# VectorE's gating work of a pair of token tiles laid out over other steps of the loops

**Profiler page.** How to read it: one execution, slowest core, us unless ns; L and a number is a source line. 1 busy time by engine, 2 the same in 40 slices (tenths; PEclk the granted TensorE clock), 3 DMA queues, 4 the chain that set the end, 5 groups by cost and what they waited for, 6 DMA issues and landing times.

```text
span 1170.0 us, 16873 instructions; the slowest of 8 cores (1163.6 to 1170.0 us)
## 1 busy us (share of the span) xinstructions
PE 1059.1 (91%) x5318; PEld 479.5 (41%) x5318; DVE 502.2 (43%) x669; ACT 585.3 (50%) x865; POOL 148.4 (13%) x136
## 2 busy tenths in 40 slices
PE   2587988989887898799999999999999999999997
PEld 0133444434333343344444444444444444444443
DVE  5789554559754885454434675401100100010011
ACT  3896764858845665412222587831462056116600
POOL 3489820000000110202110000000000000000000
PEclk9899998989998999899999999999999999999999
DMA  8449885449656892597980659942442244125201
GB/s 250 135 89 210 145 153 96 143 119 233 151 183 204 183 219 90 134 115 135 157 118 5 228 159 227 211 129 72 143 154 81 90 144 150 67 72 180 91 25 47
DMA packets 109992, 162.07 MB, mean 139 GB/s; under 512 B 23018, under 2 KB 72654, under 8 KB 109396
## 3 DMA queue, kind: packets, MB, share of 16 engines
q1 hardware_dynamic: 61412, 126.14, 32.9%
q0 software_dynamic: 48496, 34.87, 23.4%
HBM read 151.81 MB, written 48.23 MB: 171 GB/s over the span
## 4 chain that ended last, share of the span: by engine, by line
PE 73%; DVE 8%; issue 7%; ACT 7%; DMA 3%; POOL 2%; DVEq 0%; SPq 0%; ACTq 0%; POOLq 0%
PE ps L966 19%; PE ps L951 18%; PE ps L654 5%; PE ps L914 4%; PE ps L918 4%; DVE arena L1288 4%; PE ps L929 3%; PE ps L902 3%; PE ps L906 2%; ACT arena L995 2%; DVE arena L1285 2%; POOL arena L490 2%; PE ps L785 1%; PE ps L786 1%; PE ps L861 1%
## 5 line engine op out<-in xcount | busy, mean ns | idle before, releaser
L951 PE MATMUL ps<-arena 128*128 128x512 bf16 x1024 | 225.7, 379 | 4.1 <-ACT arena L1238 1.9
L966 PE MATMUL ps<-arena 128*128 128x512 bf16 x1024 | 221.7, 379 | 0.0
L995 ACT ACTIVATE arena<-ps 128x512 bf16<-128x512 f32 (+2 forms) x208 | 131.0, 630 | 146.7 <-PE ps L914 90.7
L1285 DVE TENSOR_TENSOR arena<-ps,arena 128x1024 bf16<-128x1024 f32 (+2 forms) x144 | 132.8, 926 | 116.0 <-ACT arena L995 84.3
L1297 DVE RECIPROCAL stats<-stats 128x1 f32<-128x1 f32 (+1 forms) x50 | 8.1, 161 | 391.0 <-ACT stats L995 391.0
L951 PEld LDWEIGHTS ps<-arena 128*128 128x128 bf16 x1024 | 99.3, 98 | 123.5 <-issue 6.9
L966 PEld LDWEIGHTS ps<-arena 128*128 128x128 bf16 x1024 | 100.2, 98 | 120.8
L998 ACT ACTIVATE tabj<-ps 128x1024 bf16<-128x1024 f32 x32 | 32.8, 1024 | 210.5 <-PE ps L966 198.3
L995 ACT ACTIVATE ps<-ps 128x512 f32<-128x512 f32 x128 | 74.7, 583 | 48.6 <-PE ps L951 48.2
L490 POOL TENSOR_TENSOR arena<-arena 128x512 f32<-128x512 f32 x64 | 88.2, 1378 | 30.7 <-ACT arena L995 23.6
L1285 DVE TENSOR_TENSOR arena<-arena 128x512 bf16<-128x512 f32 (+4 forms) x89 | 80.8, 908 | 12.5 <-DVE arena L1288 5.5
(11 more groups left out here) (153 smaller groups left out, 1285.0 us busy)
## 6 DMA issues: line engine op xcount, KB each, us to landing
arena<-wff_bf_scratch SPq DMA_DIRECT2D x64, 512.0 KB, 3.4
arena<-x SPq DMA_DIRECT2D x32, 512.0 KB, 12.2
dk<-arena SPq DMA_DIRECT2D x32, 256.0 KB, 5.4
wff_bf_scratch<-w_ff POOLq DMA_DIRECT2D x16, 512.0 KB, 11.0
dz<-arena SPq DMA_DIRECT2D x32, 256.0 KB, 2.2
arena<-dk SPq DMA_DIRECT2D x32, 256.0 KB, 6.2
arena<-dz SPq DMA_DIRECT2D x32, 256.0 KB, 6.1
bd<-arena SPq DMA_DIRECT2D x32, 256.0 KB, 5.8
```

What stands on the lines that cost most here:

```text
L951: m = pe.matmul(psb(ff1_bank(tb, f)), w1b[n % 3][:, k, (f % 2) * 128:(f % 2) * 128 + 128], hnT[:, k, tb * 512:(tb + 1) * 512], start=(k == ...
L966: m = pe.matmul(psb(2 * s + half), fT[:, f, q * 128:(q + 1) * 128], wff2[:, f, half * 512:(half + 1) * 512], start=(f == 0), stop=(f == 31))
L995: return ac.activation(out=o, in_=in_, func=func, bias=bias, scale=scale)
L1285: return ve.tensor_tensor(out=o, in0=a, in1=b, op=op)
```

**Timings so far.**

- median of 3 runs: 1204.08 us (1173.33, 1204.08, 1288.76)
- profiled execution, its own time: 1171.78 us
- span of its slowest core: 1170.0 us (all eight: 1163.6 to 1170.0)
- PE busy: 1059.1 us, 91%
- ACT busy: 585.3 us, 50%
- DVE busy: 502.2 us, 43%
- POOL busy: 148.4 us, 13%

**Reference program.**

```
xn  = rmsnorm(x, g_pre_mix)
p   = xn @ w_in                       # (2048, 4608) per batch element
z   = gelu(p[:, :1024]); u, v = split(z, 2)          # branch A
v   = layernorm(v, v_gain)                           # mean and variance over 512
s   = einsum('gts,csgd->ctgd', w_s, v in chunks of 128) + b_s
y_a = (u * s) @ w_out_a
y_b = hyena(p[:, 1024:2560]) @ w_out_b               # branch B, two long convolutions
m   = (sig_a * y_a + sig_b * y_b) @ w_o
h   = x + rmsnorm(m);  out = h + rmsnorm(relu(rmsnorm(h) @ w_ff1)**2 @ w_ff2)
```

**Modification.** In VectorE's `gate_slot`, the statistics of a pair's first tile go from slot 4 to slot 5, those of its second from slot 0 to slot 1 of the next pair's slots, the normalisation of the first tile from slot 1 to slot 2 and that of the second from slot 2 to slot 6. The products with u stay in slots 4 and 0. Slots 0, 1, 2 and 4 held VectorE's gating work; now 0, 1, 2, 4, 5 and 6 hold it. No operation is added or dropped.

```diff
             def gate_slot(t):
                 j, s = t // 8, t % 8
-                if s == 4 and j < 8:
+                if s == 5 and j < 8:
                     gate_stats(2 * j)
-                elif s == 0 and 1 <= j < 9:
+                elif s == 1 and 1 <= j < 9:
                     gate_stats(2 * j - 1)
-                if s == 1 and 1 <= j < 9:
+                elif s == 2 and 1 <= j < 9:
                     gate_in(2 * j - 2)
-                elif s == 2 and 1 <= j < 9:
+                elif s == 6 and 1 <= j < 9:
                     gate_in(2 * j - 1)
                 elif s == 4 and 1 <= j < 9:
                     gate_out(2 * j - 2)
```

**Effect.** The edit cost 0.91% of the run time.

| | before | after |
|---|---|---|
| median of all runs | 1174.29 us | 1183.54 us |
| ratio after to before | | 1.0091, 95% interval 1.0073 to 1.0108 |
| spans of the cores in the profiled execution | 1163.6 to 1170.0 us | 1171.6 to 1182.7 us |

(Single executions with a lower granted clock on some cores took up to 161 us longer, here and in the experiments; ratios and comparisons leave them out.) By the ratio the change costs about 0.9%, 10.7 us. The time lies in two stretches. The table cuts each core's trace at TensorE's own marks: the last transform of the signal in the first loop, first and last of it in the second loop, the first matmul of the merge. Each number is the median of the eight cores, in us.

What follows compares the result with a forecast made beforehand. Neither TensorE nor VectorE was full, so waits between them counted; a pair stayed about 20 us, near VectorE's 19 us with gaps. 1171.8 us less 1 to 2 us gave 1171 us, range 1163 to 1190.

Steps and rivals of the forecast that it cites:

- the results of the second convolution: Stretch after the second loop: last product with u no longer behind statistics, 1 us less, partly given back by later normalisations.
- where the wait would come: Second loop, slots 2 and 6: normalisation ends about 4.4 us, TensorE reaches the mix about 3.1; waits some 1.4 us.
- what would be removed: Second loop, slots 0 to 2: VectorE's pile goes, and with it TensorE's 1.4 us wait per pair, 5.8 us in all.
- the relief: Second loop: slot 0 drops to about 1.9 us of VectorE; of 5.8 us perhaps 2 us stay as gain.
- that the mix waits would be absorbed: Second loop: despite two 1.4 us waits, a pair again takes about 20 us, VectorE's work with gaps being near 19 us.
- The prediction's own way to the other side: Mix waits not absorbed, 1.4 us for each of 16 tiles, old gains smaller: about 17 us net, 1189 us; no chance given.

**Why the prediction was wrong.**

The forecast was 1171 us with a range of 1163 to 1190, a gain of 1 to 2 us. Measured was a loss of 0.9%, 1183.54 us. The time lies in the range; the direction is wrong. (A mix is TensorE's spatial gating of one tile, `gate_mix`; the normalisation is VectorE's work on v that it reads, `gate_in`; the loop is the second loop of 32 steps, and a pair of tiles takes eight of its steps.)

**The main cause.** In the changed kernel each normalisation is VectorE's work of the slot just ahead of the mix that needs it, and TensorE stands still for it. In the second loop core 1's TensorE waited 15.4 us before nine mixes, where it had waited for none; in return 10.6 us of other waits went away. Behind the longest of the new waits, about 2 us, TensorE's granted clock fell to its lower level on six of eight cores (0.61 over 4 us on core 1, against 1.00 before). With the mix reading the tile before, so that this dependence alone was gone and every instruction kept its place, the loop went from 81.7 to 75.7 us, the results of the second convolution from 46.3 to 41.6 us, and the kernel took 1172.2 and 1173.3 us, as long as the kernel before. The whole loss is that wait, with the lower clock behind it: of the loop's 4.8 us, about 3.5 us show on the two cores whose clock did not fall there, and the other 1.3 us are the clock.

**Right: where the wait would come.** The prediction saw both normalisations one slot ahead of their mixes, with TensorE at the mix 3.1 us after the start of the step and the normalisation done at 4.4 us. Two pairs of steps read in the trace have 3.2 us, and 4.5 and 4.9 us, so waits of 1.59 and 1.99 us against a forecast of 1.4 us. The nine waits of the loop took 1.31 to 2.07 us, 1.7 us in the mean: the term was some 0.3 us too small. The product ahead of the normalisation began 2.0 us into the step, not 1.7.

**Right, but too small: what would be removed.** TensorE's wait of 5.8 us for a late copy in the loop vanished as foreseen; that smaller ones would go with it, 10.6 us on core 1 in all, was not. The gain of the relief is real: with the mix's wait taken away the loop was 1.2 us shorter than before the change.

**Wrong: that the mix waits would be absorbed.** This is the step that failed. The prediction counted two waits of 1.4 us a pair, over 11 us in the loop by its own figures, and set them aside because VectorE's work "with the gaps" was near 19 us, so that a pair would take about 20 us whatever TensorE did. It wrote 5.0 us for two steps with a mix and kept 2 us of the 5.8 us as gain, so only 3.8 us of its 11 us of waits were to cost anything. Measured, a pair took 19.8 us before and 21.1 us after (76.9 and 81.7 us for 31 steps). In one pair with the clock at its upper level throughout, the four other slots ran at TensorE's own pace, 4.97 us for two steps, and made up for nothing, while the two pairs of steps with a mix took 5.24 and 5.63 us, 20.8 us together. VectorE's 19 us were no floor either: with the same instructions in slots 0, 1, 4, 5 and 6, and each normalisation with one free slot ahead of its mix, a pair took 18.6 us (72.0 us for 31 steps) and VectorE was busy 18.9 us of 20. What bound the loop was in turn one wait or another, and a wait that is put on an engine which then works on at its own pace is a loss in full, less the waits that go away for it. The prediction's own way to the other side had the right mechanism, with 1189 us; two things kept the loss smaller: the old waits that went away were 10.6 us in place of the 5.8 us it counted, and on core 1 only 11 of the 16 mixes waited over 1 us, 19.3 us in all in place of 22. The fall of the clock behind the waits stands in neither forecast.

**Wrong: the results of the second convolution.** One microsecond of gain, partly given back, was forecast; the stretch grew by 4.4 us. The gain came (TensorE's waits for products with u fell from 4.1 to 2.9 us on core 5), but the last two mixes each waited 1.94 us and the one before them 1.3 us, 5.2 us against the 1.2 us gained. On core 5 the wait for a load grew too, from 0.5 to 2.4 us; over the cores it was 0.3 to 1.6 us before and none to 4.3 us after, and why isn't shown. With the order of before in these last slots alone the stretch fell to 43.3 us and the kernel's ratio from 1.0091 to 1.0037.

**Which part of the change.** The second tile's normalisation in slot 6, alone, gave a ratio of 1.0028 of the whole change's 1.0091. By subtraction the rest comes with the statistics and the first tile's normalisation, which were not tried apart. In the steps read, the statistics moved to slot 1 don't push the normalisation of slot 2: they end 1.8 us into the step, and the product ahead of the normalisation begins 2.0 us into it, behind ScalarE's copy, as it does in slot 6, where no statistics stand ahead.

The Trainium skill, page "PSUM — Partial Sum Buffer", section "Engine vs sequencer instructions", says that the queues of ScalarE, VectorE and GpSimdE are strict FIFO and that matmuls start and complete in program order. The trace agrees for TensorE: in the 1.99 us before the mix it had the next step's transform behind it in its program, and started it only behind the last matmul of the mix, at 409.84 us, though ScalarE had read the transform's two PSUM banks out by 407.90 us.

What stays open: why the gain of 4.9 us in the loop, in the order with one free slot between each normalisation and its mix, came to only some 2.7 us in the whole time. Its later stretches are within 0.6 us of before, the stretch up to the end of the first loop is 1.3 us longer; the time is that of the slowest of eight cores, and the stretches are medians. Open too is why the clock fell behind some waits of about 2 us and not behind others.

**What to carry to other kernels.**

When work moves later on an engine that feeds another, measure its distance to the consumer, not the evenness of the load: here a normalisation that ends 1.3 to 1.7 us behind the point where TensorE arrives cost 0.9%, while the same instructions with each normalisation one slot earlier, and the statistics moved to match, gained 0.2%. A stall on the engine whose other steps run at its own pace isn't absorbed by an average of 85 to 90% busy; to call it hidden, a slack must be named that it eats. A stall can also cost more than its length: behind stalls of about 2 us TensorE's granted clock fell to its lower level on some cores, and each fall made the loop about 1.5 us longer. In the tail of a software pipeline, with its loop over, the same short distance cost more for each use: the order of before in the tail alone gave back 3.0 us for two mixes, against 6.0 us for eight mixes in the loop without the dependence.

**What the runs showed that was not expected.**

- The loop of the kernel before, with VectorE 17.3 us busy of 20 and TensorE 17.9 us, could be shortened by 6% (76.9 to 72.0 us) by the order of work alone.
- TensorE's granted clock fell in the second loop only in kernels whose mixes waited there: in the changed one, in that with the order of before in the last slots, and in that with the second tile's normalisation moved alone (on four of its eight cores, one of them behind a wait of 2.16 us for a transfer). It is also why the cores differ so much in the changed kernel's loop, 80.2 to 83.6 us, against 76.8 to 77.2 us before.
- Between the two instructions of a normalisation VectorE idles 0.17 us, but once in the changed kernel's loop, on each of the eight cores, 0.53 us (on core 1 from 407.88 us). GpSimd's power on the statistics doesn't account for it: on core 1 it ended 0.49 us ahead of the normalisation there and 0.35 to 0.52 us ahead of it in the other three pairs, where the gap was 0.17 us. The gap was there with the mix moved and with the mix's wait gone too, and absent with the statistics in slot 0. Its cause isn't shown.
